# Latents' diff heads taken two steps at a time: both score pairs, then both products, with the projections in parts between

**Profiler page.** How to read it: one execution, slowest core, us unless ns; L and a number is a source line. 1 busy time by engine, 2 the same in 40 slices (tenths; PEclk the granted TensorE clock), 3 DMA queues, 4 the chain that set the end, 5 groups by cost and what they waited for, 6 DMA issues and landing times.

```text
span 3477.6 us, 70482 instructions; the slowest of 8 cores (3467.5 to 3477.6 us)
## 1 busy us (share of the span) xinstructions
PE 3073.6 (88%) x26864; PEld 1794.7 (52%) x26864; DVE 1682.6 (48%) x4232; ACT 1976.4 (57%) x2532; POOL 220.5 (6%) x272
## 2 busy tenths in 40 slices
PE   3989999998899999889999997999997879787886
PEld 2545656544465654546565444555554536454453
DVE  2265554435545544455553535444453553636446
ACT  3546777553677765267777525777844434344342
POOL 0100000010000000100000010000001101010110
PEclk8999999999999999999999999999998989898997
DMA  9412225033111121521112241111034626264452
GB/s 205 67 15 24 24 24 68 21 55 49 24 24 24 26 39 25 74 29 18 17 28 38 38 67 11 12 12 15 14 85 111 105 42 87 55 81 84 52 102 62
DMA packets 285495, 169.87 MB, mean 49 GB/s; under 512 B 168560, under 2 KB 276464, under 8 KB 283120
## 3 DMA queue, kind: packets, MB, share of 16 engines
q0 software_dynamic: 228544, 99.11, 24.6%
q1 hardware_dynamic: 56624, 66.27, 6.0%
HBM read 230.88 MB, written 33.55 MB: 76 GB/s over the span
## 4 chain that ended last, share of the span: by engine, by line
PE 71%; DVE 11%; ACT 7%; issue 6%; DMA 4%; SPq 1%; DVEq 0%; ACTq 0%; POOLq 0%
PE ps L555 29%; PE ps L921 17%; PE ps L887 10%; PE ps L812 10%; ACT arena L1022 5%; DVE arena L1357 4%; DVE arena L1370 3%; ACT arena L1026 1%; PE ps L831 1%; DMA arena<-dfts 1%; DMA ndv<-arena 1%; DMA wblk<-w_in 1%; DVE mixT L1357 1%; DMA wblk<-w_ada 1%; PE ps L852 1%
## 5 line engine op out<-in xcount | busy, mean ns | idle before, releaser
L1022 ACT ACTIVATE arena<-ps 128x1024 bf16<-128x1024 f32 (+2 forms) x1438 | 1374.5, 1016 | 435.3 <-PE ps L887 378.9
L921 PE MATMUL ps<-arena 128*128 128x129 bf16 (+1 forms) x11232 | 869.6, 220 | 57.8 <-DVE arena L1370 28.6
L921 PEld LDWEIGHTS ps<-arena 128*128 128x128 bf16 x11232 | 622.2, 99 | 397.0 <-issue 388.1
L887 PE MATMUL ps<-arena 64*128 64x512 bf16 (+3 forms) x3168 | 556.7, 366 | 68.5 <-ACT arena L1022 57.4
L812 PE MATMUL ps<-hT,wblk 128*128 128x512 bf16 x1792 | 440.5, 387 | 13.6 <-DVE arena L1357 4.8
L555 PE MATMUL ps<-wblk,hT 128*128 128x128 bf16 (+1 forms) x4608 | 410.4, 248 | 15.6 <-DVE arena L1357 13.2
L1370 DVE COPY arena<-ps 128x387 f32<-128x387 f32 (+3 forms) x492 | 236.8, 523 | 372.0 <-PE ps L921 202.3
L555 PE MATMUL ps<-hT,wblk 128*128 128x512 bf16 x1536 | 346.6, 388 | 42.9 <-DVE hT L1456 26.7
L1357 DVE TENSOR_TENSOR arena<-arena 128x512 bf16<-128x512 f32 (+2 forms) x498 | 340.4, 686 | 81.8 <-DMA ngt<-norm_g_fm 30.1
L555 PEld LDWEIGHTS ps<-wblk,hT 128*128 128x128 bf16 x4608 | 353.1, 100 | 48.7 <-issue 19.6
L555 PE MATMUL ps<-mixT,wblk 128*128 128x512 bf16 x1536 | 342.7, 384 | 11.2 <-DVE mixT L1365 9.8
(11 more groups left out here) (79 smaller groups left out, 1795.7 us busy)
## 6 DMA issues: line engine op xcount, KB each, us to landing
wblk<-w_in POOLq DMA_DIRECT2D x112, 256.0 KB, 6.4
wblk<-w_ada POOLq DMA_DIRECT2D x24, 1024.0 KB, 10.6
wblk<-w_in POOLq DMA_DIRECT2D x16, 1024.0 KB, 9.6
arena<-dfts SPq DMA_DIRECT2D x16, 1024.0 KB, 8.9
wblk<-w_out POOLq DMA_DIRECT2D x16, 1024.0 KB, 9.5
arena<-xs SPq DMA_DIRECT2D x16, 512.0 KB, 9.8
ys<-arena SPq DMA_DIRECT2D x16, 512.0 KB, 5.5
ndk<-arena SPq DMA_DIRECT2D x64, 128.0 KB, 2.2
```

Of the source, the lines that this page charges most:

```text
L887: mm = pe.e.matmul(out=M.psum.ap[:, b0 + lane, col:col + n * 128], lhsT=KT[rows, j * 128:(j + 1) * 128], rhs=QT[rows, s.q0 + qt0 * 128:s.q ...
L921: mm = pe.e.matmul(out=acc, lhsT=et[:, lane, col + t * 128:col + (t + 1) * 128], rhs=vv, start=bank not in begun, stop=s.last, skip_group_ ...
L1022: return act.e.activation(**kw).then_inc(M.act_wrote.up(name), 1)
```

**Starting point.**

- time, median of 3 runs: 3476.96 us (lowest 3476.5)
- profiled execution: 3479.05 us
- its span, slowest core: 3477.6 us
- granted TensorE clock, the eight cores: 0.952 to 0.96
- TensorE (PE) busy: 3073.6 us, 88%
- ScalarE (ACT) busy: 1976.4 us, 57%
- VectorE (DVE) busy: 1682.6 us, 48%
- chain that ended last: PE 71%, DVE 11%, ACT 7%, issue 6%

**Computes.**

```python
s = jnp.einsum('bqhcd,bkhcd->bhcqk', qblk, k).astype(jnp.float32) * scale   # c: the two maps
p = jax.nn.softmax(s, axis=-1)
w = p[:, :, 0] - lam * p[:, :, 1]
return jnp.einsum('bhqk,bkhd->bqhd', w.astype(v.dtype), v)
...
k_all = jnp.concatenate([apply_rope(ka, cos_a, sin_a), kc_a...], axis=1)
oa = diff_attention(apply_rope(qa, cos_a, sin_a), k_all, v_all, lam)
```

**Patch.** The steps of the four latent heads are taken in pairs. TensorE waits for E of the pair's second step, then issues both following score pairs, then both steps' products, then both steps' parts of units. The window steps and the context path keep single steps. Units of heads 1 to 3 are now cut as those of head 0 were: q and k into three parts, v into four; and `place` starts no new unit in a step in which another has just ended, where slots allow. `place` still counts single steps.

```diff
-                    if first == 0 and self.sample and s.parts and s.parts[-1][2] == s.parts[-1][3] and due < 2 and (
+                    if self.sample and s.parts and s.parts[-1][2] == s.parts[-1][3] and due < 2 and (
                             n + 3 < len(slots)):
                         break
...
-        if self.sample and u[1] == 0:
+        if self.sample:
             if u[0] in ("q", "k"):
                 return [(0, 3, 8), (3, 6, 8), (6, 8, 8)]
             if u[0] == "v":
...
-    for s in lay.steps:
-        pe.wait_ge(M.act_wrote, M.act_wrote.at((g, "E", s.i)))
-        if s.i + lay.ahead < len(lay.steps):
-            pe_scores(M, pe, lay, lay.steps[s.i + lay.ahead])
-        if s.cuts:
-            pe.wait_ge(M.dve_wrote, M.dve_wrote.at((g, "cut", s.i)))
-        pe_products(M, pe, lay, s)
-        for part in s.parts:
-            pe_unit(M, pe, lay, part[0], ring, *part[1:])
+
+    i = 0
+    while i < len(lay.steps):
+        group = lay.steps[i:i + (2 if lay.sample and lay.steps[i].h < 4 else 1)]
+        i += len(group)
+        pe.wait_ge(M.act_wrote, M.act_wrote.at((g, "E", group[-1].i)))
+        for s in group:
+            if s.i + lay.ahead < len(lay.steps):
+                pe_scores(M, pe, lay, lay.steps[s.i + lay.ahead])
+        for s in group:
+            if s.cuts:
+                pe.wait_ge(M.dve_wrote, M.dve_wrote.at((g, "cut", s.i)))
+            pe_products(M, pe, lay, s)
+        for s in group:
+            for part in s.parts:
+                pe_unit(M, pe, lay, part[0], ring, *part[1:])
```

**After the run.** New time over old: 1.0751, so slower.

The changed kernel took 3738.52 us (median), against 3477.53 us for the kernel before: ratio 1.0751, 95% interval 1.0726 to 1.0775, or +261 us. The forecast was 3585 us, with a range up to 3680 us: the way was right, the size was less than half of it. The profiled execution of the changed kernel is a disturbed one (3838.86 us, granted clock 0.897 to 0.921), so its stretches are read on its core 4 where the rows show a clock of 1.00, its sums over the whole span hold some time at a lower clock, and ratios leave disturbed executions out.

A forecast was written before the change was run, and what follows sets the result against it. The prediction took a circular wait between TensorE and ScalarE, at least 2.54 us a pair, as the bound. Per layer 13 us plus 14 us, over four layers about +108 us, gave 3585 us, range 3490 to 3680 us.

The forecast's parts named there:

- the last head: Last latent head, almost no projections left: from about 2.17 to about 2.55 us a pair, +0.38 us, 14 us per layer.
- the least time of a pair: Latents' heads: two exponentials, 1.94 us, plus 0.6 us until the next exponential starts; at least 2.54 us a pair.
- the saved switches: TensorE, latents' heads: pairing removes about half the switches between scores and products, an estimated 0.24 us per pair.
- the pair of a projecting head at 2.65 us: Heads with interleaved projections: old 2.53 us equals the least time; pairs with two parts and bank 7 waits add 0.12 us.
- the waits for bank 7: Projecting pairs: a part beginning right after a unit's end in the same pair waits for bank 7, emptied in 0.69 us.
- The two terms: Per layer: 108 projecting pairs x 0.12 = 13 us, and the last head's 36 pairs x 0.38 = 14 us.

**Why the direction was right and the size wrong.**

**The main cause.** TensorE issues both next score pairs only after the second exponential of a pair, and the products of both steps behind them. There are only two pairs of score banks, so a group of two uses up the whole distance that TensorE and ScalarE had between them: they run in turns of 2.57 us, where a pair of the last head took 1.97 us before. A run that put scores and products back into single order, with the projection units whole and still standing together behind each two steps, took 1.0111 of the kernel before; with both grouped and the units whole it was 1.0733, and the full change was 1.0751. The grouping is thus 6.2 of the 7.5 per cent, some 216 of 261 us. A run that kept the grouped products and whole units but let the first next score follow the first exponential took 1.0365. It splits the 6.2 points: 3.7 (about 128 us) are the wait for the second exponential, 2.5 (about 88 us) the products behind the second wait. These shares belong to this order of adding; with cut units the early score gave back 3.1 points.

**Right: the least time of a pair.** It was forecast as two exponentials and a handover, 1.94 + 0.6 = 2.54 us. The trace shows 1.94 + 0.63 = 2.57 us in 30 of 34 turns of a last head: 0.14 us from the end of the exponentials to the scores, 0.49 us from there to the next exponential. The Trainium skill, "Perfetto Trace Analysis", section "Optimization Strategy", says that the same gap repeating on the engine that should be saturated can mean too little SBUF or PSUM for the next tile. The trace agrees in part: 0.63 us of idle ScalarE stands in every such turn, but with the same two pairs of score banks and ungrouped steps a pair took 1.97 us, so two pairs were too few only for steps in groups of two.

**Right, but of little use: the saved switches.** Half the changes between scores and products were estimated to save 0.24 us per pair. Four scores and sixteen products took 2032.47 - 2031.01 = 1.46 us, against 2 x 0.88 = 1.76 us for two single steps: 0.30 us saved. TensorE spends it waiting.

**Wrong, the step that failed: the pair of a projecting head at 2.65 us.** The forecast set the least time, 2.54 us, beside the old average of 2.53 us, found them equal and added 0.12 us. Measured: from 2.55 to 2.99 us, +0.44 us. Read head by head, the twelve projecting heads grew by 167 us together, where 52 us were forecast. A least time does not average out. The old average was that of uneven pairs: in layers 1 and 2 about a third held no unit and took 1.91 us, the others took 2.90 us. The light ones could even be shorter than ScalarE's 1.94 us (the shortest took 1.76 us), because ScalarE had got ahead during a heavy step. Grouped with whole units, the light pairs rise to 2.62 us and the heavy ones, which gain nothing, take 3.10 us. In the full change, where the cut units reach about nine pairs in ten, these take 3.02 us. TensorE has about 1.5 us of work in a pair without units and about 1 us of waiting; a pair with a whole q unit takes 3.29 us. In 200 us of these heads TensorE waited 2.8 us before, and 45 us after the change.

**Wrong in part: the waits for bank 7.** They came, as forecast, where a unit starts in the pair in which another ended: 1.01 us behind a transpose, 3.85 us for that pair. But they are not a cost beside the other: with whole units they nearly vanished, the wait for ScalarE rose from 17.6 to 39.0 us in 200 us, and the kernel took 3736.8 us against 3738.5. The Trainium skill, "Perfetto Trace Analysis", section "Optimizing Tensor Performance", Matmuls, advises that independent matmul groups rotate through different PSUM banks so that emptying one overlaps the next. The trace agrees: with one bank for all units, what had been hidden behind a step's scores and products became a wait of 1 us once units stood side by side. No run here used more banks for them.

**Mis-sized: the last head.** It was to rise from 2.17 (78 us for the head) to 2.55 us a pair, +0.38. The new level was right (2.57 us). The old one was too high: the last head took 76.1 us in layer 0, which has additional modulation units there, and 70.9 us in layers 1 and 2, 1.97 us a pair. So the rise is 0.60 us, and the four last heads grew by 83 us, where 55 us were forecast.

The two terms, 167 + 83 = 250 us, make nearly all of the measured 261 us.

**Not foreseen: cutting the units is a loss by itself.** With single steps and cut units the kernel took 3556.93 us, ratio 1.022. The matmuls of a unit add 1.73 us whether whole or cut; what grew is TensorE's waiting for VectorE, in the three projecting heads of layer 1 from 3 to 17 us. In pairs this is hidden, since TensorE waits anyway.

**What to carry to other kernels.**

When a producer and a consumer share N buffers (here two), a group of N steps behind one wait leaves nothing in flight, and the two engines take turns; group fewer steps than there are buffers, or leave the order alone. A new least time must be laid against each step of an uneven sequence, not against its average: light steps are lifted to it and heavy ones do not shrink, so even a least time equal to the old average costs (here 2.55 to 2.99 us, +17%, where +5% was forecast). And a wait that is seen in a trace is worth removing only if no other takes its place: here the waits of 1 us for a bank nearly vanished and nothing was gained.

**What the runs showed that was not expected.**

- Moving one unit's eight matmuls of 512 columns from one place to three left their cost at 1.73 us, and still the cuts alone made the kernel 2.2% slower, mostly by added waits for VectorE.
- In the run with only the units' parts paired, a wait of 2.75 us of TensorE for VectorE was followed by 6.8 us at a granted clock of 0.50; in the last layer such stretches add up to 27 us, against 7 us before.
- With four scores in a row and sixteen products in a row, the two steps take 0.30 us less than apart (1.46 against 1.76 us), a little more than the 0.24 us worked out from the columns.
- Three exponential buffers, which no row of the kernel before showed as a limit, became one as soon as products were grouped: ScalarE waited 0.28 us for the products in each turn of 2.22 us.
